# A state-space scan inside a 12-part network kernel: from steps over two tokens to steps over four

**Trace summary.** How to read it: one execution, slowest core, us unless ns; L and a number is a source line. 1 busy time by engine, 2 the same in 40 slices (tenths; PEclk the granted TensorE clock), 3 DMA queues, 4 the chain that set the end, 5 groups by cost and what they waited for, 6 DMA issues and landing times.

```text
span 2373.7 us, 45911 instructions
## 1 busy us (share of the span) xinstructions
PE 2221.8 (94%) x17790; PEld 2022.3 (85%) x17790; DVE 1620.5 (68%) x2822; ACT 1302.2 (55%) x2272; POOL 932.1 (39%) x798
## 2 busy tenths in 40 slices
PE   7999877999999999899999999999998899998997
PEld 7999766988888998788888899788888888987886
DVE  3779897588631776687578756838867656546874
ACT  4543665466444666665456556646644455545662
POOL 1311598022168555421012147752214445455211
PEclk9999899999999999999999999999999889999999
DMA  5675300455636544355445554334563222223552
GB/s 189 206 206 186 100 2 1 142 186 187 202 133 185 162 135 133 126 190 194 147 146 191 197 174 151 131 116 151 188 199 122 75 88 84 89 87 127 188 198 94
DMA packets 103723, 344.59 MB, mean 145 GB/s; under 512 B 16176, under 2 KB 22000, under 8 KB 103136
## 3 DMA queue, kind: packets, MB, share of 16 engines
q1 hardware_dynamic: 102432, 339.16, 43.1%
q0 software_dynamic: 1088, 2.61, 0.5%
HBM read 340.56 MB, written 1.16 MB: 144 GB/s over the span
## 4 chain that ended last, share of the span: by engine, by line
PE 76%; DVE 9%; POOL 6%; issue 5%; ACT 3%; ACTq 0%; POOLq 0%; DVEq 0%
PE ps L177 23%; PE ps L176 11%; PE ps L164 10%; PE ps L165 10%; PE ps L166 10%; PE ps L174 2%; POOL s_parts L1518 2%; POOL lo L141 1%; PE ps L175 1%; POOL s_parts L1523 1%; POOL s_parts L1524 1%; DVE ps L2096 1%; ACT hi L102 1%; PE ps L1802 1%; DVE h_parts L373 1%
## 5 line engine op out<-in xcount | busy, mean ns | idle before, releaser
L102 ACT ACTIVATE hi<-raw 128x1024 fp32r<-128x1024 f32 x623 | 651.0, 1053 | 304.9 <-PE ps L177 151.8
L124 DVE TENSOR_TENSOR lo<-raw,hi 128x1024 fp32r<-128x1024 f32 x421 | 511.7, 1222 | 155.0 <-ACT hi L102 154.4
L141 POOL TENSOR_TENSOR lo<-raw,hi 128x512 fp32r<-128x512 f32 x384 | 496.1, 1319 | 283.2 <-ACT hi L102 282.9
L177 PE MATMUL ps<-h_parts,hi 128*128 128x512 f32 x1540 | 553.8, 398 | 0.0
L164 PE MATMUL ps<-h_parts,hi 128*128 128x256 f32 x1624 | 484.8, 299 | 29.8 <-POOL lo L141 9.9
L165 PE MATMUL ps<-h_parts,hi 128*128 128x256 f32 x1624 | 467.9, 288 | 0.0
L166 PE MATMUL ps<-h_parts,lo 128*128 128x256 f32 x1624 | 467.7, 288 | 0.0
L176 PE MATMUL ps<-h_parts,lo 128*128 128x256 f32 x1540 | 434.2, 282 | 3.5 <-DVE h_parts L373 3.5
L164 PEld LDWEIGHTS ps<-h_parts,hi 128*128 128x128 f32 x1624 | 320.0, 197 | 38.7 <-issue 14.2
L177 PEld LDWEIGHTS ps<-h_parts,hi 128*128 128x128 f32 x1540 | 291.7, 189 | 59.8
L165 PEld LDWEIGHTS ps<-h_parts,hi 128*128 128x128 f32 x1624 | 320.5, 197 | 0.6
(11 more groups left out here) (548 smaller groups left out, 4031.9 us busy)
## 6 DMA issues: line engine op xcount, KB each, us to landing
raw<-in_weights SPq DMA_DIRECT2D x623, 512.0 KB, 3.3
at_bias<-bias_group SPq DMA_DIRECT2D x64, 64.0 KB, 2.7
consts<-in_consts SPq DMA_DIRECT2D x1, 1314.5 KB, 10.5
s_cT<-in_s_b SPq DMA_DIRECT2D x1, 1024.0 KB, 7.8
s_cw<-in_s_c SPq DMA_DIRECT2D x1, 1024.0 KB, 9.9
s_parts<-in_s_bn SPq DMA_DIRECT2D x4, 256.0 KB, 9.4
s_cT<-s_rows POOLq DMA_DIRECT2D x16, 64.0 KB, 9.7
at_bias<-bias_groups SPq DMA_DIRECT2D x16, 64.0 KB, 2.7
```

The costliest lines, as they stand in the source:

```text
L102: act.activation(k.hi[:, item % CUT, :], k.raw[:, item % RAW, :], ACT.Copy).then_inc(k.item_rounded, 1)
L124: engine.tensor_tensor(k.lo[:, item % CUT, :], k.raw[:, item % RAW, :], k.hi[:, item % CUT, :].bitcast(F32), ALU.subtract)\
L141: ins = pool.tensor_tensor(k.lo[:, item % CUT, at], k.raw[:, item % RAW, at], k.hi[:, item % CUT, at].bitcast(F32), ALU.subtract)
L177: return pe.matmul(out, wh, both, start=False, stop=stop, **more)
```

**Timings so far.**

| what | before |
|---|---|
| time, median of 3 (lowest, highest) | 2388.33 us (2383.7, 2388.99) |
| profiled execution: its time, its span | 2375.55 us, 2373.7 us |
| PE, DVE, ACT, POOL busy over the span | 94%, 68%, 55%, 39% |
| 336 to 352 us (within the scan): PE, DVE, ACT, POOL busy of 16.00 us | 11.48, 14.67, 9.56, 15.11 |
| granted PE clock, share of full speed, 270 to 276 / 276 to 286 / 286 to 384 us | 0.50 / 0.65 / 1.00 |
| first drives of the scan, last output product (us from the span's start) | 268.4, 412.3 |

**Reference program.**

```python
def _s5_direction(u, lam_re, lam_im, log_dt, b_re, b_im, c_re, c_im, reverse):
    ...
    lam_bar = jnp.exp(lam * dt)
    b_bar = ((lam_bar - 1.0) / lam)[..., None] * lax.complex(b_re.astype(f32), b_im.astype(f32))
    bu = lax.complex(jnp.einsum('bsgp,gnp->bsgn', u, b_bar.real),
                     jnp.einsum('bsgp,gnp->bsgn', u, b_bar.imag))
    a = jnp.broadcast_to(lam_bar, bu.shape)
    ...
    _, hs = lax.associative_scan(combine, (a, bu), axis=1, reverse=reverse)
    c = lax.complex(c_re.astype(f32), c_im.astype(f32))
    return jnp.einsum('gpn,bsgn->bsgp', c, hs).real

def s5_mixer(h, lam_re, lam_im, log_dt, b_re, b_im, c_re, c_im, d_skip, w_glu):
    ...
    y = (y_fwd + y_bwd).reshape(b, s, d) + d_skip.astype(jnp.float32) * hf
    g = jax.nn.gelu(y).astype(h.dtype)
    val, gate = jnp.split(g @ w_glu, 2, axis=-1)
    return val * jax.nn.sigmoid(gate)
```

**Patch.** The recurrence goes over four tokens with the fourth power of the factor. A step handles two pairs of groups in both directions, so there are 16 steps with eight scans of 64 columns each (before: 32 steps with four scans of 128). The drive tables now have four powers and the output tables four powers; they are kept without the zeros that part the two groups of a pair. For the drives the input tile is masked instead, once for each half, and each product fills 64 of the 128 partitions. For the outputs ACT masks the tables of a step just ahead of it. The terms of lags 0, 1 and 2 within four tokens are formed by products of their own, their tables (`lags`) step by step; before, only lag 0 was, and all its tables ahead of the first step. The angles of all steps are formed on POOL beside the feed-forward part, as are the powers of the drive table. The buffer of the split activations is given up during the scan to make room.

```diff
-NP = ST // 2
-C = T // 2
+STEPS = ST // 4
+PH = 4
+Q = T // PH
+C = 2 * Q
+LAGS = PH - 1
...
+    def drive_powers(self, pool):
...
+        for p in range(PH - 1):
...
+            done(pool.tensor_tensor(t, im, Li, ALU.mult))
+            done(pool.tensor_tensor(new_re, re, Lr, ALU.mult))
...
+    def fractions(self, pool):
...
+            done(pool.tensor_tensor(turns, spread(time, 1, 16), spread(rate, 2, Q), ALU.mult))
+            done(pool.tensor_tensor(near, turns, big, ALU.add))
+            done(pool.tensor_tensor(near, near, big, ALU.subtract))
+            done(pool.tensor_tensor(turns, near, turns, ALU.subtract))
...
             def drives(q):
...
-                for d in range(2):
-                    for a in range(2):
-                        for s in range(2):
-                            for p in (q, q + 1):
-                                kt, j = order[p]
-                                rows = slice(32 * j, 32 * j + 32)
-                                mm[p] = pe.matmul(k.ps[:, DRIVE_BANKS[p % 3], (2 * d + a) * C:(2 * d + a + 1) * C],
-                                                  t.bT[rows, int(s == d), a, d, kt, :, :].rearrange("p a b -> p (a b)"),
-                                                  k.h[rows, kt, s * C:(s + 1) * C], start=(s == 0), stop=(s == 1), tile_position=(32 * j, 0))
+                for d in range(2):
+                    for a in range(2):
+                        for jl in range(2):
+                            rows, at = rows_of(q, jl)
+                            col = kt % 2 * T + (2 * d + a) * Q
+                            for s in range(PH):
+                                power = PH - 1 - s if d == 0 else s
+                                table = t.bT[rows, power, a, :].rearrange("p (t d n) -> p t d n", d=2, t=KT)[:, kt, d, :]
+                                for half in range(2):
+                                    mm = pe.matmul(k.ps[SN * half:SN * half + SN, at // 32, col:col + Q], table,
+                                                   hm[rows, kt % 2, half, s * Q:(s + 1) * Q], start=(s == 0), stop=(s == PH - 1),
+                                                   tile_position=(at, SN * half))
+                mm.then_inc(s_bu.s, 1)
+            def lags(q):
...
+                for d in range(2):
+                    for a in range(2):
+                        for jl in range(2):
+                            rows, at = rows_of(q, jl)
+                            of = 2 * d + jl
+                            mm = pe.matmul(k.ps[rows, LAG_BANK, d * LAGS * 32:(d + 1) * LAGS * 32], t.own_b[:, a, q % 2 * 4 + of, :],
+                                           cm[:, q % 2, a:2 * LAGS:2, of, :], start=(a == 0), stop=(a == 1), tile_position=(0, at))
             def own(kt):
-                for s in range(2):
-                    mm = pe.matmul(k.ps[:, 2 + kt % 2, s * C:(s + 1) * C], kd[:, s, kt, :], k.h[:, kt, s * C:(s + 1) * C],
-                                   start=False, stop=True, skip_group_check=True)
+                for lag in range(LAGS):
+                    for d in range(2):
+                        first_in, first_out = (0, lag) if d == 0 else (1 + lag, 1)
+                        n = (LAGS - lag) * Q
+                        for j in range(4):
+                            rows = slice(32 * j, 32 * j + 32)
+                            pe.matmul(k.ps[rows, Y_BANK + kt % 2, first_out * Q:first_out * Q + n], kd[rows, kt % 2, d * LAGS + lag, :],
+                                      k.h[rows, kt, first_in * Q:first_in * Q + n], ..., tile_position=(32 * j, 32 * j), skip_group_check=True)
+            def outputs(q):
...
+                pe.wait_ge(s_prod.s, q + 1)
+                for d in range(2):
+                    near = LAGS if d == 0 else 0
+                    for s in (near, *(s for s in range(PH) if s != near)):
...
+                        for v in range(2):
+                            for jl in range(2):
+                                rows, at = rows_of(q, jl)
+                                mm = pe.matmul(k.ps[rows, Y_BANK + kt % 2, s * Q + to:s * Q + to + n], cm[:, q % 2, 2 * power + v, 2 * d + jl, :],
+                                               H[:, q % 2, v, d * C + jl * Q + of:d * C + jl * Q + of + n],
...
-            for n in range(chunks):
-                lag0(n)
             drives(0)
-            for q, (kt, j) in enumerate(order):
...
+            drives(1)
+            lags(0)
+            for q in range(STEPS):
+                kt = q // 2
+                if q + 2 < STEPS:
+                    drives(q + 2)
+                if q + 1 < STEPS:
+                    lags(q + 1)
...
+                if q % 2 == 1:
+                    own(kt)
+                outputs(q)
...
         def _(act):
+            def masked_tile(kt):
...
+                for half in range(2):
+                    ins = act.activation(hm[:, kt % 2, half, :], k.h[:, kt, :], ACT.Copy, scale=const(k, "b_half")[:, half:half + 1])
+            def masked_outputs(q):
...
+                for half in range(2):
+                    ins = act.activation(cm[:, q % 2, :, :, SP_ * half:SP_ * half + SP_], source, ACT.Copy,
+                                         scale=const(k, "c_half")[:, half:half + 1])
...
         def _(dve):
...
-                    for d in range(2):
-                        c = cidx(kt, j, d)
-                        decay = spread(t.r2[:, c:c + 1], 1, C)
+                    for d in range(2):
+                        for jl in range(2):
+                            c = 4 * step_at(q) + 2 * d + jl
+                            at = slice(d * C + jl * Q, d * C + jl * Q + Q)
+                            decay = spread(t.r2[:, c:c + 1], 1, Q)
```

More of the change, by code:

```diff
@@ L550, in _ @@
             if side:
[L551 to L555, removed]
+                side.spread_rows(pool)
+                side.drive_powers(pool)
+                side.fractions(pool)
                 pool.wait_ge(k.hidden_done.s, b_hid + FT)
@@ L1007, with step_at, phases_apart, phases @@
 ST = 2 * SG // 2
-NP = ST // 2
-C = T // 2
[L1012 to L1030, removed]
+STEPS = ST // 4
[3 more added lines that the diff above has]
+LAGS = PH - 1
+TURN_BANK = 4
+LAG_BANK = 5
+SUM_BANK = 4
+Y_BANK = 6
+LAMBDA_TICK, FACTOR_TICK, STARTED_TICK, TABLE_TICK = 8, 22, 28, 46
+DRIVE_OPS, ANGLE_OPS = 18, 16
+def step_at(q):
+    return q % 2 * KT + q // 2
+def phases_apart(ap):
+    return ap.rearrange("p (c s) -> p s c", s=PH)
+def phases(ap):
+    return ap.rearrange("p (s c) -> p s c", s=PH)
 class S5Tables:
@@ L1049, in __init__ @@
         self.rows_dram = nc.dram_tensor("s5_rows", (ST, 2, P), F32, kind="Internal").ap()
-        flat = self.cT[:, :, :, :, :, :].rearrange("p a b c d e -> p (a b c d e)")
-        self.lam_rows, self.b_raw, self.wb, self.xb = (flat[:, 2048 * j:2048 * (j + 1)].rearrange("p (a n) -> p a n", a=2)
-                                                       for j in range(4))
         self.V, self.A, self.side, self.rows = k.s5v, k.s5a, k.side_here, k.s5_rows
-        self.flipped, self.masked = k.turned, k.s5_masked
+        self.flipped = k.turned
@@ new lines, in scan_buffers, with in_place_of_parts @@
+        self.lam_rows = self.parts[:, :, :, :, :].rearrange("p a b c n -> p a (b c n)")
+        self.other = self.g[:, :, :, :].rearrange("p a b n -> p (a b n)")
+    def in_place_of_parts(self, ctx):
+        nc = self.k.nc
+        self.cm = ctx.enter_context(nc.sbuf_tensor("s5_masked_c", [P, 2, 2 * PH, 4, 2 * SP_], F32, side="right"))
+        self.H = ctx.enter_context(nc.sbuf_tensor("s5_states", [P, 2, 2, T], F32, side="right"))
+        self.hm = ctx.enter_context(nc.sbuf_tensor("s5_masked_h", [P, 2, 2, T], F32, side="right"))
+        self.own_b = ctx.enter_context(nc.sbuf_tensor("s5_own_b", [P, 2, 8, 2 * SP_], F32, side="right"))
+        self.kd = ctx.enter_context(nc.sbuf_tensor("s5_own", [P, 2, 2 * LAGS, 2 * SP_], F32, side="right"))
@@ L1080, in fetch @@
         sp.dma_start(self.lam[:, :, :], k.ins["s5_lam"]).then_inc(self.side.s, 16)
-        sp.dma_start(self.b_raw.rearrange("p a n -> p (a n)"), k.ins["s5_b"]).then_inc(self.side.s, 16)
+        sp.dma_start(self.bT[:, 0, :, :].rearrange("p a n -> p (a n)"), k.ins["s5_b"]).then_inc(self.side.s, 16)
         sp.dma_start(self.cw[:, 0:2, :, :].rearrange("p a b c -> p (a b c)"), k.ins["s5_c"]).then_inc(self.side.s, 16)
[L1083 to L1092, removed]
@@ L1113, in table @@
-    def table(self, act, q):
-        k, tab = self.k, self.tab
-        act.wait_ge(k.s5_ang.s, q + 1)
+    def table(self, act, q):
+        k = self.k
+        cos, sin = (self.tab[q % 3][:, a, :] for a in range(2))
+        turns = self.turns.rearrange("p g (s n) -> p (g s) n", n=T)[:, step_at(q), :]
         if q >= 3:
             act.wait_ge(k.s5_prod.s, q - 2)
[L1119 to L1124, removed]
-        act.wait_ge(k.s5_abs.s, q + 1)
```

(220 more changed lines are left out.)

228 lines of the change are left out of this document (90 added, 138 removed).

**After the run.** Slower: a run takes 1.3% more time than it did.

The change made the kernel slower: 2416.61 us median of 4 runs (2409.04 to 2427.28) against 2386.01 us (2381.49 to 2388.99) for the kernel before. The ratio of the two, as the record gives it, is 1.0133, 95% interval 1.0088 to 1.0178. The forecast was 2374 us, within 2350 to 2398 us.

What follows compares the result with a forecast made beforehand. PE was to bound the scan at 115 us against POOL's 133 before: 18 us saved, less about 4 us for low clock, leaves 14 us. Predicted 2374 us, range 2350 to 2398 us.

Steps and rivals of the forecast that it cites:

- The step that failed: Feed-forward part: PE stays the bound and POOL's 34 products fit there, priced at no added time.
- The scan: Scan: the bound moves from POOL, about 133 us, to PE, 115 us in all, a gain of 18 us.
- a low clock: Start of the scan: PE's clock at 0.50 and 0.65; drives at half clock cost about 4 us more.
- The term that was off: Drives on PE in a scan step: 128 records at an estimated 30 ns each, 3.8 us.
- The outputs: Output products on PE in a scan step: 64 records, estimated at 1.9 us.
- the lag terms: Lag products on PE in a scan step: 16 records, estimated at 0.7 us.
- the own terms: Own-term products on PE in a scan step: 24 records, estimated at 0.7 us.
- The forecast for DVE: DVE in the scan: two 512-wide products (689 ns) and eight shorter scans, 4.6 us a step, 74 us in all.
- The 4 us of own-drive tables: Ahead of the first scan step: 4 us of own-drive tables go, but a third cosine table and the masked tile come in.
- The strongest way to be slower: Scan: drives of the two halves don't overlap, 60 ns each, scan 176 us, ending near 2430 us; no separate chance given.
- The milder form: Scan on PE: short stalls of its instruction stream as a milder way to be slower; no size or separate chance given.

**Why the prediction was wrong.**

**The main cause.** The new kernel forms the powers of the drive table and the fractions of a turn on POOL, beside the feed-forward part, in 34 products of 128x1024 from SBUF. DVE, which cuts the weights for PE in that part, was already 91 to 97% busy there (160 to 210 us), mostly with instructions that take both inputs from SBUF. Such an instruction and a product on POOL exclude each other: most of these DVE instructions waited about 2 us for a product of POOL. A cut of 1.22 us took 3.3 us, a block of 8.63 us took 24 us, PE ran dry, and the scan began 60 us later (first drives at 328.3 us, 268.4 before). With these products replaced by 10 memsets of the same tiles, so that both tables are left out, the kernel took 2354.5 us instead of 2416.6, 32 us less than before the change. With the same products on DVE it took 2382.5 us. With 12 such products added to the kernel before, unused, it took 2404.6 us instead of 2386.6.

**The step that failed** was one sentence: beside the feed-forward part PE stays the bound and POOL's 34 products fit there. It priced the products by POOL's idle time alone. POOL had that time, and 30 memsets of 28.7 us in all, added to the kernel before, did fit there (2387.1 us). What it put at nothing is what a product on POOL does to DVE, 62 us in sum. Even the smaller thing, that DVE had next to no slack in those blocks, was in the profile: DVE was busy for 19.3 of the 20 us from 190 to 210 us. The kernel before has POOL work in the same part too (eight masks of 2.8 to 4.7 us), but these take one tile as input. The block beside about three of them took 9.72 us instead of 8.63; that they cost so little told nothing of products with two inputs, and the 1.1 us was a hint that was passed over.

**The scan was right in kind, and its gain was sized too low.** POOL was its bound (4.03 us a step for 32 steps), and PE became it, as forecast: PE was busy for 113.5 of the 122 us from 328 to 450 us. The forecast gave 18 us less for the scan and took 4 back for a low clock. From the first drives to the glu's first product, 23 us less were measured in the new kernel, 25 with the products on DVE and 28 with the memsets in their place, one profiled execution each. The term that was off is the drives: 128 records took 2.7 us and not 3.8 at full clock. The outputs (1.96 us against 1.9), the lag terms (0.6 to 0.85 against 0.7) and the own terms (1.51 us every other step against 0.7 each) were as estimated. Two steps in a row took 12.3 us, 6.15 each, where 7.2 were forecast; sixteen of these would be 98 us and not 115. The forecast for DVE, 4.6 us a step, left out two additions of 256 columns (0.43 and 0.42 us) and took 0.4 us for scans that took 0.27; DVE was not the bound, so neither mattered. The 4 us of own-drive tables ahead of the first step, which the forecast set against a third cosine table and the masked tile, came to 0.7 us less: from the sums of squares to the first drives it was 8.5 us before and 7.8 after.

**The clock** was lower at the start of the scan, as the forecast had it: 0.50 to 0.56 from 328 to 345 us. The drives of the first two steps took 7.91 us and those of the third 4.57, where 2.74 a step is the time at full clock, so that is the 4 us of the forecast. It fell again later (0.83 and 0.77 from 375 to 395 us, 0.67 from 435 to 445 us), where the kernel before had 1.00 from 286 to 384 us. The forecast had no term for that, and no run parts out what it cost.

**The strongest way to be slower**, as the prediction had it, was that the drives of the two halves share rows and don't overlap, which would have ended near 2430 us. They do overlap (21 ns a record of 64 columns). That the kernel came out slower, as in that rival, is by chance and not by its reason. The milder form, short stalls of PE's instruction stream, stayed small: about 5 us of idle time of PE in the whole scan are put down to it.

**What is open.** How POOL's masks with one SBUF input get by DVE with so little waiting was not tried. The time that the change could have if the same tables came about without POOL's reads is bounded by the 2354.5 us of the variant that leaves them out; with the products on DVE it was 2382.5 us, which is not told apart from the kernel before (ratio 0.9986, 0.9966 to 1.0006).

**What to carry to other kernels.**

Idle POOL is not free POOL. Before moving elementwise work to it, look at what DVE does in the same stretch. If DVE is nearly full with instructions that take two inputs from SBUF, each product on POOL can cost DVE up to its own length (1.6 to 2.1 us of waiting for each such DVE instruction here), and it can be cheaper to give the work to DVE itself (2382.5 us against 2416.6 here). Two things went well together here: memsets on POOL beside any of this work of DVE, and products on POOL beside a DVE stage that takes one input from PSUM, as in this scan.

A full DVE in the profile may be a waiting DVE: compare the mean length of the same instruction with another stretch before calling it work.

**What the runs showed of the hardware that was not expected.**

- An instruction on DVE with two SBUF inputs and a product on POOL took strict turns: 1.22 us of DVE work was recorded as 3.3 us, 0.42 us as 2.0 to 2.5 us, POOL's 2.4 us as 3.2 to 3.4 us. The record of the waiting instruction holds the wait, so neither engine shows idle time.
- Memsets on POOL beside the same DVE instructions cost nothing that shows: 30 of 955 ns, with PE busy for all 10.00 us of every 10, and 2387.1 us against 2386.6.
- Masks on POOL with one SBUF input (four in 13.1 us) held the same DVE instructions back by less than 2 us in all.
- 64-column float32 drives on 32x64 tiles of PE, two columns of tiles in turn, went at 21 ns a record.
- A product of 128x1024 on DVE whose two inputs are both spread (each element read several times over) took 2.03 us, the others 1.22 us.
